# The first row group's output projection inside the sample rows' mixing of a hybrid decoder layer

### What is the reference?

```
h = rmsnorm(x);  proj = h @ w_in  ->  z, xBC, dt, q, k, v
y_ssd = gated_norm(ssd_scan(conv(xBC), dt, ...), z)      # 8 heads x 64, state 128
y_att = sliding_window_attention(q, k, v, sinks)          # 8 q heads, 2 kv heads
x = x + rmsnorm(concat(y_ssd, y_att) @ w_out)
x = x + rmsnorm(cross_attention(rmsnorm(x) @ w_xq, memory keys, values) @ w_xo)
x = x + rmsnorm((silu(hf @ w_gate) * (hf @ w_up)) @ w_down),  hf = rmsnorm(x)
```

### Which lines change?

The stage w0, the first group's output projection, moves from the cross block into the sample rows' mixing.

- TensorE: its 8 panels are cut into 32 parts of 6 matmuls (two tiles k). `out_parts(n)` issues the next n parts: 4 before the halo transposes, 8 before `cum`, 1 after the turned gates, 1 after the zeroing ahead of the loop, 1 in each of the 8 passes of the loop, 6 after it, 1 after the turned cache keys, 2 and 1 in the first half of the attention.
- ScalarE: the high parts of group 0 (4 copies) at the block's beginning, and at eight points a panel's evacuation (`panel_out`, into `mixT(0)`) with a high part of weights (`panel_hi`).
- VectorE: the low parts of group 0 after its first two copies, and `panel_lo(1)` to `panel_lo(7)` at set points: behind the split, behind the convolution, behind `adtx`, ahead of the loop, in it after samples 3 and 7, and behind `un`. The high and low part of panel 0 are made at the end of the mixers block.
- SP: the weights of the first three panels are loaded at the end of the mixers block, ahead of the stores of the memory keys and values; the other five behind the loads of the first three states.
- Space: the weights' ring now stays in use, so the window cache goes to spare room in `proj`, its turned keys to `k_xc`. The x rows of group 0 get a tile of their own, `x_first`, since the projection's output takes the place of group 0 in `xm`; the FFN's gains go there later.
- The transposes pca, pcb and rawa, rawb become one batch of 8 of 35 rows, `raw`, where pca and pcb stood; s_conv is stored from `gpre`.
- The loops over samples are written out.
- Cross: the block begins with w1: weights 8 and 9, split(1), then w1. The memory keys' transposes move to panels 6 and 7 of w1. SP loads weights 8 and 9, the gains, the x rows of group 0, weights 10, the memory keys and values, weights 11, the x rows of group 1, weights 12.

The diff, cut to its core:

```diff
@@ build_mixers, sync
             for n in range(MEM0, NPANELS_1):
                 load_panel(n)
+            for j in range(3):
+                load_out_panel(sp, io, S["lo_done"], raw, raw_full, j)
@@ mix_samples, sync
         for b in range(3):
             load_state(b)
+        for j in range(3, KT):
+            load_out_panel(sp, io, S["lo_done"], raw, raw_full, j)
@@ mix_samples, scalar
+        def panel_hi(j):
+            n = NPANELS_1 + j
+            act.wait_ge(raw_full[n % 3], out_panel_full(j))
+            if j > 1:
+                act.wait_ge(S["panel_done"], ready(n - 2))
+            act.activation(w_hi[:, panel_slot(j)], raw[:, n % 3], ACT.Copy).then_inc(S["hi_done"], 1)
+
+        def panel_out(j):
+            n = NPANELS_1 + j
+            act.wait_ge(S["panel_done"], ready(n))
+            act.activation(mixT(0)[:, j, :], bank[n % 2][:, 0:384], ACT.Copy).then_inc(S["evac_done"], 1)
+
+        for i in range(4):
+            act.activation(h_hi[:, 2 * i:2 * i + 2, :], mixT(0)[:, 2 * i:2 * i + 2, :], ACT.Copy).then_inc(*step("act", f"sp{i}"))
+        panel_hi(1)
...
+        panel_out(0)
+        panel_hi(2)
+        act.wait_ge(*after("pe", "raw"))
...
         act.activation(dl, du, ACT.Ln).then_inc(*step("act", "ln"))
+        panel_out(1)
+        panel_hi(3)
...
+        panel_out(2)
+        panel_hi(4)
+        for n in range(NB):
...
+            if n in (2, 6):
+                panel_out(3 + n // 4)
+                panel_hi(5 + n // 4)
@@ mix_samples, vector
+        def panel_lo(j):
+            n, slot = NPANELS_1 + j, panel_slot(j)
+            dve.wait_ge(S["hi_done"], ready(n))
+            dve.tensor_tensor(w_lo[:, slot], raw[:, n % 3], w_hi[:, slot].bitcast(F32), ALU.subtract).then_inc(S["lo_done"], 1)
...
+        for i in range(4):
+            dve.wait_ge(*after("act", f"sp{i}"))
+            dve.tensor_tensor(h_lo[:, 2 * i:2 * i + 2, :], mixT(0)[:, 2 * i:2 * i + 2, :], h_hi[:, 2 * i:2 * i + 2, :].bitcast(F32),
+                              ALU.subtract).then_inc(*step("dve", f"sl{i}"))
+        panel_lo(1)
         dve.wait_ge(*after("act", "halo2"))
...
+        panel_lo(2)
         dve.wait_ge(*after("act", "tz"))
@@ mix_samples, tensor
+        def part(j, q):
+            n, slot = NPANELS_1 + j, panel_slot(j)
+            if j == 0:
+                pe.wait_ge(*after("dve", f"sl{q}"))
+            if q == 0:
+                pe.wait_ge(S["lo_done"], ready(n))
+                if j > 1:
+                    pe.wait_ge(S["evac_done"], ready(n - 2))
+            for k in (2 * q, 2 * q + 1):
+                for v, (a, b) in enumerate(((w_hi, h_hi), (w_hi, h_lo), (w_lo, h_hi))):
+                    ins = pe.matmul(bank[n % 2][:, 0:384], a[:, slot, k, :], b[:, k, :], start=(k == 0 and v == 0),
+                                    stop=(k == KT - 1 and v == 2))
...
+        out_parts(4)
         pe.wait_ge(loaded, 48)
...
         pe.matmul(bank[5][:, 0:160], selt, m4, start=True, stop=True).then_inc(*step("pe", "sels"))
+        out_parts(8)
         pe.wait_ge(*after("dve", "adt"))
...
+        for n in range(NB):
...
             ins.then_inc(stT_pe, 1)
+            out_parts(1)
             pe.wait_ge(btm_done, ready(n))
...
+        out_parts(6)
         pe.wait_ge(*after("dve", "un1"))
@@ walk (cross)
-    split(0)
     do["start"]()
     split(1)
-    stage("w0", {(2, 2): [("mem", "k", 0)], (3, 2): [("mem", "k", 1)]})
-    stage("w1", {(1, 0): [("split", 2)], (1, 2): [("post", "w", 0)], (3, 2): [("post", "w", 1)], (5, 2): [("post", "w", 2)]})
+    stage("w1", {(1, 0): [("split", 2)], (1, 2): [("post", "w", 0)], (3, 2): [("post", "w", 1)], (5, 2): [("post", "w", 2)],
+                 (6, 2): [("mem", "k", 0)], (7, 2): [("mem", "k", 1)]})
```

More of the change, by code:

```diff
@@ L65, in bc, with out_panel_full, load_out_panel @@
     return ap.broadcast_to(shape)
+def out_panel_full(j):
+    return 32 * ((NPANELS_1 + j % 3) // 3) + 48 * (j // 3 + 1)
+def load_out_panel(sp, io, lo_done, raw, raw_full, j):
+    n = NPANELS_1 + j
+    sp.wait_ge(lo_done, ready(n - 3))
+    cols = io["w_out"][:, P * j:P * j + P]
+    sp.dma_start(raw[:, n % 3, 0:4], cols[0:SSD_W].rearrange("(k p) n -> p k n", p=P)).then_inc(raw_full[n % 3], 16)
+    for v in range(2):
+        sp.dma_start(raw[HD * v:HD * v + HD, n % 3, 4:8],
+                     cols[SSD_W + 256 * v:SSD_W + 256 * v + 256].rearrange("(k p) n -> p k n", p=HD)).then_inc(raw_full[n % 3], 16)
 def halves(g):
@@ L1148, in mix_samples @@
     kvt = take(R, 2, P)
-    ck, cv, ckT = (w["raw"][:, n] for n in range(3))
+    ck, cv = take(P, NB, P), proj[:, 0, 0:NB, 3:3 + P]
+    ckT = w["k_xc"]
+    raw, w_hi, w_lo, h_hi, h_lo = (w[n] for n in ("raw", "w_hi", "w_lo", "h_hi", "h_lo"))
+    S, raw_full = w["S"], w["raw_full"]
+    panel_slot = lambda j: (j + 1) % 2
     as_state = lambda a: a.rearrange("p (j n) -> p j n", j=4)
@@ L1300, in _ @@
         ins.then_inc(*step("act", "halo2"))
+        panel_out(0)
+        panel_hi(2)
+        act.wait_ge(*after("pe", "raw"))
+        for hf, name in enumerate(("rawa", "rawb")):
+            act.activation(w["gpre"][0:3 + R, 512 * hf:512 * hf + 512], bank[2 + hf][0:3 + R, :], ACT.Copy).then_inc(*step("act", name))
         act.wait_ge(*after("dve", "a3"))
@@ L1461, in _, with out_parts @@
         credit(pe, stT_pe, yoff_done, ch_done)
+        def part(j, q):
[10 more added lines that the diff above has]
+                                    stop=(k == KT - 1 and v == 2))
+            if q == 3:
+                ins.then_inc(S["panel_done"], 1)
+        parts = iter([(j, q) for j in range(KT) for q in range(4)])
+        def out_parts(count):
+            for _ in range(count):
+                part(*next(parts))
         for j in range(4):
-            ins = pe.transpose(bank[0][:, P * j:P * j + P], w["st"][:, P * j:P * j + P], ident[:])
+            ins = pe.transpose(bank[2][:, P * j:P * j + P], w["st"][:, P * j:P * j + P], ident[:])
         ins.then_inc(*step("pe", "psT"))
-        pe.transpose(bank[1][:, 0:P], w["kv"][:, 1, :], ident[:]).then_inc(*step("pe", "pkT"))
+        pe.transpose(bank[3][:, 0:P], w["kv"][:, 1, :], ident[:]).then_inc(*step("pe", "pkT"))
+        out_parts(4)
         pe.wait_ge(loaded, 48)
@@ L1472, in _ @@
         pe.wait_ge(*after("dve", "pkT"))
-        for m, name in enumerate(("pca", "pcb")):
-            for k in range(4):
-                ins = pe.transpose(bank[m][0:3, P * k:P * k + P], proj[:, 0, 4 * m + k, off - 3:off], ident[:])
-            ins.then_inc(*step("pe", name))
+        for k in range(8):
+            ins = pe.transpose(bank[2 + k // 4][0:3 + R, P * (k % 4):P * (k % 4) + P], proj[:, 0, k, off - 3:off + R], ident[:])
+        ins.then_inc(*step("pe", "raw"))
         pe.wait_ge(*after("pool", "a8"))
@@ L1488, in _ @@
         ins.then_inc(*step("pe", "tot"))
+        pe.wait_ge(*after("act", "rawb"))
         for j in range(4):
@@ new lines, in _ @@
+        out_parts(1)
+        pe.wait_ge(*after("pool", "xdd"))
+        for n in range(NB):
+            s, r = n % 2, n % 4
+            pe.wait_ge(state_full[r], 16 * (n // 4) + 16)
+            pe.wait_ge(stT_done, ready(n - 1))
+            for j in range(4):
+                ins = pe.transpose(bank[2][:, P * j:P * j + P], sn[r][:, j, :], ident[:])
+            ins.then_inc(stT_pe, 1)
+            out_parts(1)
+            pe.wait_ge(btm_done, ready(n))
+            pe.wait_ge(snew_done, ready(n - 1))
+            for j in range(4):
+                ins = pe.matmul(bank[5][:, P * j:P * j + P], xdd[:, P * j:P * j + P], btm[:, s, j // 2, :], start=True, stop=True)
+            ins.then_inc(ch_done, 1)
+            pe.wait_ge(stT_done, ready(n))
+            pe.wait_ge(ctm_done, ready(n))
+            for q in range(2):
+                ins = pe.matmul(bank[6][0:R, 256 * q:256 * q + 256], ctm[:, s, q, :], stT[:, s, 256 * q:256 * q + 256],
+                                start=False, stop=True, skip_group_check=True)
+            ins.then_inc(yoff_done, 1)
@@ L1563, in _ @@
             ins.then_inc(*step("pe", f"sc{hf}"))
+            if hf == 0:
+                out_parts(2)
             pe.wait_ge(*after("act", f"e{hf}1"))
@@ L1572, in _ @@
             ins.then_inc(*step("pe", f"pnT{hf}"))
+            if hf == 0:
+                out_parts(1)
+                assert next(parts, None) is None
             pe.wait_ge(*after("act", f"pn{hf}"))
```

130 lines of the change are left out of this document (57 added, 73 removed).

### What did one profiled run look like?

One profiled execution on the slowest core, in us unless ns is written; L12 is line 12 of the kernel. 1 busy time (PEld: TensorE's weight loads), 2 busy tenths in 40 slices (PEclk: granted clock), 3 DMA queues, 4 the chain that ended last, 5 costly groups with the idle time before them and its releaser, 6 DMA issues. The chain is left out here.

```text
span 1803.2 us, 27806 instructions
## 1 busy us (share of the span) xinstructions
PE 1664.9 (92%) x10749; PEld 1573.9 (87%) x10749; DVE 887.5 (49%) x1161; ACT 752.5 (42%) x1357; POOL 229.1 (13%) x319
## 2 busy tenths in 40 slices
PE   7999888798686998999999999999999999999996
PEld 7988777677556998899978999999999999999996
DVE  3467666676443465534446444433344443355543
ACT  4555555554323454533335333333333333244432
POOL 2113223223200012212231000000000000000000
PEclk9999999899776999999999999999999999999998
DMA  6433232223326554444354544443344444355651
GB/s 188 117 106 74 66 109 61 71 82 96 117 83 185 146 151 129 120 150 138 111 170 124 165 123 128 130 143 111 105 152 128 128 141 124 110 166 170 177 166 59
DMA packets 383825, 226.27 MB, mean 125 GB/s; under 512 B 34915, under 2 KB 373967, under 8 KB 383714
## 3 DMA queue, kind: packets, MB, share of 16 engines
q1 hardware_dynamic: 379122, 208.19, 40.1%
q0 software_dynamic: 4608, 16.78, 2.6%
HBM read 215.88 MB, written 10.07 MB: 125 GB/s over the span
## 5 line engine op out<-in xcount | busy, mean ns | idle before, releaser
L2578 DVE TENSOR_TENSOR ffn_lo<-ffn_raw,ffn_hi 128x1024 fp32r<-128x1024 f32 (+1 forms) x178 | 237.3, 1333 | 360.2 <-ACT ffn_hi L2506 360.2
L2645 PE MATMUL f_bank<-next_hi,ffn_hi 128*128 128x384 f32 (+1 forms) x1056 | 343.7, 325 | 10.1 <-DVE ffn_lo L2578 8.4
L2645 PE MATMUL f_bank<-next_lo,ffn_hi 128*128 128x384 f32 (+1 forms) x1056 | 342.4, 324 | 0.0
L2645 PE MATMUL f_bank<-next_hi,ffn_lo 128*128 128x384 f32 (+1 forms) x1056 | 342.3, 324 | 0.0
L2506 ACT ACTIVATE ffn_hi<-ffn_raw 128x1024 fp32r<-128x1024 f32 (+1 forms) x178 | 203.3, 1143 | 232.8 <-PE f_bank L2645 232.8
L2645 PEld LDWEIGHTS f_bank<-next_hi,ffn_hi 128*128 128x128 f32 x1056 | 199.9, 189 | 11.3 <-issue 9.2
L2645 PEld LDWEIGHTS f_bank<-next_lo,ffn_hi 128*128 128x128 f32 x1056 | 200.0, 189 | 0.0
L2645 PEld LDWEIGHTS f_bank<-next_hi,ffn_lo 128*128 128x128 f32 x1056 | 199.8, 189 | 0.0
L2645 PE MATMUL f_bank<-f_ahi,ffn_hi 128*128 128x384 f32 (+1 forms) x528 | 171.1, 324 | 0.2 <-DVE ffn_lo L2578 0.2
L2645 PE MATMUL f_bank<-f_ahi,ffn_lo 128*128 128x384 f32 (+1 forms) x528 | 170.5, 323 | 0.0
L2645 PE MATMUL f_bank<-f_alo,ffn_hi 128*128 128x384 f32 (+1 forms) x528 | 170.5, 323 | 0.0
(11 more groups left out here) (457 smaller groups left out, 3121.4 us busy)
## 6 DMA issues: line engine op xcount, KB each, us to landing
ffn_raw<-w_gate SPq DMA_DIRECT2D x66, 512.0 KB, 3.7
ffn_raw<-w_up SPq DMA_DIRECT2D x66, 512.0 KB, 3.8
ffn_raw<-w_down SPq DMA_DIRECT2D x48, 704.0 KB, 4.5
a_raw<-w_in SPq DMA_DIRECT2D x108, 256.0 KB, 3.3
b_raw<-w_xq SPq DMA_DIRECT2D x24, 512.0 KB, 3.8
b_raw<-w_xo SPq DMA_DIRECT2D x24, 512.0 KB, 4.0
xm<-x_prompt SPq DMA_DIRECT2D x16, 512.0 KB, 4.9
ffn_raw<-cache_mem_k POOLq DMA_DIRECT2D x16, 512.0 KB, 4.9
```

The lines of the kernel that those rows point to most:

```text
L2578: dve.tensor_tensor(w_lo[:, s % 2, 0:kt], raw[:, s, 0:kt], w_hi[:, s % 2, 0:kt].bitcast(F32), ALU.subtract)\
L2645: ins = pe.matmul(out, a[:, s % 2, k, :], b[:, k0 + k, 0:w], start=(first and k == 0 and m == 0), stop=(last and k == kt - 1 and m == 2))
```

### How long did it take before?

| | us |
|---|---|
| median of 3 runs | 1808.37 (1806.17 to 1808.86) |
| the profiled execution | 1804.97 |
| its span, first to last instruction | 1803.2 |

### What was predicted before the run?

The mixing was taken as bound by a chain through all engines, w0 by TensorE alone. Terms −28.5 (w0), +0.5 (DMA), +4.4 (mixing), +0.3 (GpSimd) gave −23.3 us from 1808.4: 1785 us, range 1780 to 1794.

### Faster or slower?

The edit saved 1.5% of the run time.

| | before | after |
|---|---|---|
| median of 4 runs each, same chip | 1808.61 (1806.17 to 1810.70) | 1780.89 (1775.23 to 1787.01) |
| profiled execution | 1804.97 | 1778.77 |
| its span | 1803.2 | 1776.9 |

The ratio is 0.9848, 95% interval 0.9811 to 0.9885: 20.8 to 34.2 us faster, 27.7 in the medians. The forecast was 1785.

The account below looks back on a forecast made before the run.

Parts of the forecast that it names:

- the second part: Cross block: w0's 37.8 us go, less transposes 1.6, low clock 2.1 and w1's later start 5.6, giving 28.5.
- rival 2: DMA crowding in w1: late weights hold ScalarE, three loads at about 1.5 each, 4 to 5 us, 1790; chance 0.10.
- Start: Mixing's beginning: panel 0's four parts ahead of the halo transposes, partly at the low clock, cost +3.3 us.
- To the loop: Mixing ahead of the state loop: parts mostly hidden in waits, higher clock and merged transposes give back; sum −0.6 us.
- Loop: State loop: one part in each of 8 passes is bare at 1.04, +8.3 us, a pass of 3.7.
- Tail: Mixing behind the loop: y chain +0.9, bare parts 1.0 and 0.3, higher clock −5.5; sum −3.3 us.
- VectorE beside GpSimd: Mixing's start: group 0's four subtractions meet GpSimd's eight selects; charged 0.3 us, between 0 and 1.
- The sum: Whole kernel: −28.5 + 0.5 (DMA) + 4.4 (mixing) + 0.3 (GpSimd) = −23.3 us, giving 1785.
- (1): Rival: the clock doesn't stay up before the loop, 12 to 14 us back, 1798; chance 0.10.
- (4): Rival: the loop itself runs at the low clock, pass 7.2, mixing 59 longer, 1839; chance 0.04.
- (3): Rival: VectorE's seven low parts in the mixing are not hidden, all bare +7 us, 1792; chance 0.07.
- (5): Rival: TensorE only waits elsewhere, 28 us more mixing, no change within 0.2%, 1808; chance 0.03.

Follow-up runs that it names:

- again: The changed kernel once more, unaltered: 1781.36 us, ratio to the kernel before 0.9869.
- split_first: Changed kernel with split(1) put ahead of the high parts of the first two weights in the cross block: 1780.34 us, ratio to before 0.9868.
- best: Changed kernel with split(1) first, third weights loaded earlier, panels 5 and 6 low parts before VectorE's loop wait, one part moved from loop to attention: 1774.60 us.
- lo_twice: Changed kernel with each of VectorE's seven low parts inside the mixing made twice: 1791.77 us, ratio to before 0.9921.
- Products_sixth: Changed kernel with each of the 32 parts issuing one product instead of six, other engines unaltered: ratio to before 0.9870.
- lo7_twice: Changed kernel with only panel 7's low part in the mixing made twice: ratio to before 0.9874.
- five_fill: best_five with four useless products on TensorE at the cross block's beginning, in its wait for w1's first low part: 1776.30 us, ratio to before 0.9829.
- best_five: best with one of the six parts behind the state loop moved into the attention's second half: 1775.72 us, ratio to before 0.9833.

### Why was the prediction right?

- *"So the second part gives 37.8 − 1.6 − 2.1 − 5.6 = 28.5 us"*, and 0.5 for DMA: 28.0. Measured 37.76 − 5.12 − 3.91 = 28.7. The later start of w1 is 5.1 instead of 5.6: weights at 563.67 and 566.07, split from 567.03, VectorE's share of it to 571.86. The order of the steps is as forecast, but the size was in part luck, since it hangs on when the second weights come: in `again` they came later, and w1 began 7.3 later. w1's surplus, 3.9 for forecast 4.2, is made otherwise than I had it. The transposes are 1.6; 22 slow products against 3 before are 2.8 instead of 2.1, because eight more of them stand behind the 3.0 us wait. Against that, the kernel before had eight transposes in its own slow stretch behind that wait, and the kernel after has them at the full clock, which gives 0.8 back (before first, then after):

```profile
621.48 1.91 PE L2249 MATMUL b_pair<-ident,b_ot 128*128 128x128 f32 x8
```

```profile
594.31 1.04 PE L2346 MATMUL b_pair<-ident,xm 128*128 128x128 f32 x8
```

  The remaining 0.3 isn't traced.
- *"By this the fifth weights of w1 come at 591"*: ScalarE gets them at 591.58. This is a little luck: counted from the mixing's last transpose, 35.0 us were forecast and 33.3 measured, and the mixing ended 2.3 later on the clock of the trace. It waits 3.28 for them and 1.14 for the fourth. My sign of error, "if ScalarE waits for DMA inside w1 for over 2 us", was thus met, with 4.4 us, and nothing was lost: TensorE has no wait behind it. The sign was badly chosen, since a wait of ScalarE counts from where it reaches TensorE. The price of a late load (rival 2) was real, though. It showed at the second weights, which in `again` hold w1's start by 2.1 us more, and at the third when w1's start moved (split_first), not at the fifth.
- *Start, "+3.3"*: +3.22. TensorE begins panel 0 at 477.07, 2.2 earlier than I had it, but the state's transposes in this execution are 2.4 earlier too. This start is itself a TensorE wait of 1.78 us ahead of `cum`, where my signs had none over 1 us; the sum had it, the sign forgot it. The clock rose 4.1 us after this start (5 taken). The halo transposes stand 9.16 behind the state's instead of 5.94.
- *To the loop, −0.6*: −0.55 (30.12 against 30.67). Over the six executions of the same code it is 29.97 to 30.66, mostly 30.6, so between −0.7 and 0. The single reasons hold: the time-step chain no longer makes TensorE wait (`cum` follows the last product), one wait of 0.70 us for panel 2's low part, and the stretch behind the time steps at 1.00 instead of 0.50.
- *Loop, "8 × 1.04 = 8.3"*: +8.24, a pass of 3.70. TensorE has no gap in it, so the part is bare.
- *Tail, −3.3*: −2.97. Here a term was wrong and another made up for it. *"The y chain begins 0.9 later: +0.9"* is hidden: best took the 0.8 away and the tail kept its length, since the six parts behind the loop (6.2 us) end no earlier than the chain. Correspondingly the clock and the other parts gave back some 1.2 less than taken.
- *VectorE beside GpSimd, "I charge 0.3"*: nothing on the path. The four subtractions took 4.16 us against 3.56 for the like four in the earlier trace rows, with GpSimd's eight selects beside them, which took 5.48 against 2.99 in the earlier trace rows:

```profile
475.92 4.16 DVE L1434 TENSOR_TENSOR a_hlo<-xm,a_hhi 128x768 fp32r<-128x768 f32 x4
```

```profile
474.71 5.48 POOL L1276 TENSOR_SCALAR_AFFINE_SELECT a_proj<-a_proj 32x32 f32<-32x32 f32 x8
```

  The Trainium skill (SBUF — State Buffer, "SBUF: two separate sides") says that a VectorE operation with both inputs in SBUF and a GpSimd operation that reads SBUF exclude each other for a whole instruction. This trace agrees in direction: VectorE's four took 0.6 us more, under the 1 us that I had worked out, and GpSimd's eight 2.5 more, for which I had charged nothing. TensorE has no wait for GpSimd there. VectorE's 0.6 cost nothing because TensorE, at the lower clock, takes 1.92 for a part and VectorE 1.04 for what the next one needs.
- *"Mixing 84 to 86 us instead of 80.7"*, +4.4: measured +4.7 (84.17 against 79.45, both to the last transpose's start).
- *The sum, −23.3*: −24.0 over the stages of the change in this execution and −20.8 in `again`; the other 2.4 of the profiled span's −26.3 lie ahead of the mixing. The measured medians differ by 27.7, and 23.3 is inside the interval. So the sum is right to some 3 us, and that the first profile is within 0.7 of it is luck.
- *The rivals.* The clock stayed up before the loop (1) and in it (4); low parts bare (3): no, by the places in lo_twice; crowding (2) only as said above; the holes were filled (5). The −1.7 for the merged transposes of the raw rows has no run of its own. Products_sixth shows the central claim by itself: with the products gone the clock goes, and the mixing is 2.4 shorter, not 27.

What I had missed is the size of the free gain beside it: the order high parts, then split, opens 5 us of the gap, of which 1.5 to 4.2 come back by the split's order alone and 2.5 more once the third weights are loaded ahead.

### What carries over to other kernels?

Where TensorE runs a chain of short steps with holes, look at its granted clock beside the holes. Here filling them with work from a neighbouring stage made 27.7 of the 33 us of products cost 2.4, since 6.2 us came back where the clock had been low. Spread the work by the chain's waits and let the fill reach over each wait, since two waits of under 1 us, 2.4 us apart, went with 6 us lost. And when a stage is to start earlier, follow the loads that it will ask for: the one that came just in time will be the new wait, and here the earlier start paid in full only with both orders.

### What did the runs show of the hardware that was not expected?

- One TensorE wait of 0.89 us left the clock at 1.00 (lo7_twice), while two of 0.97 and 0.94, 2.4 us from start to start of the products behind them, went with a fall to 0.50 for about 10 us, though TensorE was busy without a gap from 546.5 on. Nor are two short waits enough: in the kernel after, 0.42 and 0.83 us, 2.5 apart, lie ahead of the loop (498.65 and 501.15) in a stretch at 1.00. The length of a wait says little on what the clock will do.
- The same wait of 2.96 us in w1 was followed by eight slow products in five_fill and by none in best_five. These windows of the two kernels cover the wait and what follows it, five_fill first:

```profile
582.00:585.31 3.31, 0.35 (x2) 0.06 (x2) 3.27 (x4) 1.64 (x3) 0.00 (x0) 0.97 1.03 348
585.31:587.00 1.69, 1.69 (x5) 1.69 (x6) 1.04 (x1) 0.00 (x0) 0.00 (x0) 0.50 1.02 400
```

```profile
583.00:586.87 3.87, 0.91 (x6) 0.62 (x5) 3.75 (x4) 1.44 (x2) 0.06 (x1) 1.00 1.01 401
586.87:589.00 2.13, 2.13 (x12) 2.13 (x13) 1.03 (x1) 0.00 (x0) 0.00 (x0) 1.00 1.12 316
```

- Executions of one kernel on one chip differ by up to 12 us here, and the stage o1 alone by 4 (65.7 to 69.6 over twelve profiles, with 0.7 to 3.3 us of TensorE's waits for one load), while the mixing repeats to 0.7.
- VectorE's subtractions with both inputs in SBUF and GpSimd's selects took longer beside each other, GpSimd more: 1.11 us instead of 0.95 for one subtraction (median), 0.69 instead of 0.37 for one select (mean). No run here moves them apart again.
